# Attention: one reciprocal for the denominators of two heads

**Profile.** One profiled execution on the slowest core, in us unless ns is written; L12 is line 12 of the kernel. 1 busy time (PEld: TensorE's weight loads), 2 busy tenths in 40 slices (PEclk: granted clock), 3 DMA queues, 4 the chain that ended last, 5 costly groups with the idle time before them and its releaser, 6 DMA issues. The chain is left out here.

```text
span 3203.5 us, 38751 instructions
## 1 busy us (share of the span) xinstructions
PE 2964.9 (93%) x13974; PEld 2378.8 (74%) x13974; DVE 1489.3 (46%) x1693; ACT 1163.7 (36%) x1992; POOL 994.1 (31%) x560
## 2 busy tenths in 40 slices
PE   7998498989798799999999899999995999999998
PEld 5886365656566688888888777788874888888887
DVE  2001777777775444444456411433237344444553
ACT  3232676666664322222234323311114222222332
POOL 1221543343433222122256322122323122122553
PEclk9999699999999899999999899999997999999999
DMA  3100200000004121221355321412204121222653
GB/s 118 46 29 20 53 8 10 6 10 6 12 4 139 73 79 64 75 79 67 124 191 194 99 69 66 157 48 78 79 20 159 59 79 60 79 79 70 219 192 104
DMA packets 111314, 250.06 MB, mean 78 GB/s; under 512 B 40546, under 2 KB 57250, under 8 KB 103074
## 3 DMA queue, kind: packets, MB, share of 16 engines
q1 hardware_dynamic: 111140, 247.81, 22.6%
HBM read 195.42 MB, written 52.36 MB: 77 GB/s over the span
## 5 line engine op out<-in xcount | busy, mean ns | idle before, releaser
L529 DVE TENSOR_TENSOR down_p_lo<-down_raw_p,down_p_hi 128x512 fp32r<-128x512 f32 x88 | 208.9, 2383 | 202.7 <-ACT down_p_hi L438 202.7
L503 POOL TENSOR_TENSOR down_w_lo<-down_raw_w,down_w_hi 128x1024 fp32r<-128x1024 f32 x88 | 219.2, 2495 | 255.4 <-ACT down_w_hi L436 255.3
L1871 DVE TENSOR_TENSOR att_pT_lo<-banks,att_pT_hi 128x512 fp32r<-128x512 f32 (+1 forms) x296 | 203.1, 688 | 70.3 <-ACT att_pT_hi L1779 52.0
L297 PE MATMUL banks<-hT_hi,ffn_up_hia 128*128 128x512 f32 x704 | 219.0, 392 | 11.2 <-DVE ffn_up_loa L764 11.2
L752 DVE SCALAR_TENSOR_TENSOR ffn_conv_v<-banks,ffn_cw,ffn_conv_v 128x1023 f32<-128x1023 f32 x44 | 56.4, 1283 | 357.7 <-ACT ffn_conv_v L707 357.7
L1779 ACT ACTIVATE att_pT_hi<-banks 128x512 fp32r<-128x512 f32 (+1 forms) x296 | 176.6, 597 | 119.7 <-PE banks L1954 118.7
L598 PE MATMUL banks<-down_w_hi,down_p_hi 128*128 128x512 f32 x704 | 217.2, 390 | 2.0 <-DVE down_p_lo L529 2.0
L297 PE MATMUL banks<-hT_lo,ffn_up_hia 128*128 128x512 f32 x704 | 218.2, 391 | 0.0
L297 PE MATMUL banks<-hT_hi,ffn_up_loa 128*128 128x512 f32 x704 | 218.1, 391 | 0.0
L598 PE MATMUL banks<-down_w_lo,down_p_hi 128*128 128x512 f32 x704 | 216.9, 389 | 0.0
L297 PE MATMUL banks<-hT_hi,ffn_up_hib 128*128 128x512 f32 x704 | 216.8, 389 | 0.0
(11 more groups left out here) (277 smaller groups left out, 6680.6 us busy)
## 6 DMA issues: line engine op xcount, KB each, us to landing
down_raw_w<-in_ffn_w_down SPq DMA_DIRECT2D x88, 512.0 KB, 3.7
ffn_raw_upa<-in_ffn_w_up SPq DMA_DIRECT2D x22, 1024.0 KB, 5.8
ffn_raw_upb<-in_ffn_w_up SPq DMA_DIRECT2D x22, 1024.0 KB, 5.7
gated<-ffn_prod SPq DMA_DIRECT2D x44, 512.0 KB, 2.9
down_raw_p<-gated SPq DMA_DIRECT2D x88, 256.0 KB, 3.8
norm_x<-in_x SPq DMA_DIRECT2D x8, 1024.0 KB, 9.9
x_mid<-norm_x SPq DMA_DIRECT2D x16, 512.0 KB, 2.6
down_x<-x_mid SPq DMA_DIRECT2D x16, 512.0 KB, 7.9
```

The costliest lines, as they stand in the source:

```text
L297: last = nc.tensor.matmul(chip.banks[:, first_bank + half, :], w[:, k, :], h[:, k, half * HALF:(half + 1) * HALF], start=(k == 0 and j == ...
L503: self.nc.gpsimd.tensor_tensor(self.w_lo[s][:], self.raw_w[j % 2][:], self.w_hi[s][:].bitcast(F32), ALU.subtract).then_inc(self.w_lo_done, 1)
L529: self.nc.vector.tensor_tensor(self.p_lo[s][:], self.raw_p[j % 2][:], self.p_hi[s][:].bitcast(F32), ALU.subtract).then_inc(self.p_lo_done, 1)
L1871: nc.vector.tensor_tensor(pT_lo[n % 2][0:rows, :], banks[0:rows, 4 + n % 2, :], pT_hi[n % 3][0:rows, :].bitcast(F32), ALU.subtract).then_i ...
```

**Old kernel.**

| what | value |
|---|---|
| time, median of 3 | 3208.05 us (3201.88 to 3208.95) |
| profiled execution | 3205.18 us, its span 3203.5 us |
| whole span, busy | PE 2964.9 us (93%), DVE 1489.3 (46%), ACT 1163.7 (36%), POOL 994.1 (31%) |
| attention, 370 to 961 us (591 us) | PE 527.33, DVE 452.30, ACT 403.41, POOL 230.95 us busy, granted clock 0.95 |
| narrow jobs of the first group, 376 to 420 us (44 us) | PE 37.32, DVE 35.63, ACT 33.76, POOL 25.10 us busy, granted clock 0.86 |
| wider jobs, 420 to 470 us (50 us) | PE 49.52, DVE 39.02, ACT 33.10, POOL 17.60 us busy, granted clock 1.00 |

**Computes.**

```python
s = jnp.where(mask, q @ k.T * scale, NEG_BIG)
e = jnp.where(mask, jnp.exp(s - jnp.max(s, axis=-1, keepdims=True)), 0.0)
p = e / jnp.maximum(jnp.sum(e, axis=-1, keepdims=True), 1e-30)
o = o + gate[branch] * (p @ v)
```

**Change tried.** VectorE's step `invert` does nothing for an even head of a job. For an odd head it waits until that head's exponential is done, and makes one reciprocal of two columns, for the even and the odd head. The semaphore `inverted` counts pairs, and GpSimd waits for the pair of its head.

```diff
+    def head_pairs(g, c):
+
+        return g * (HEAD_JOBS // 2) + (c + 2)
+
...
                 for h in range(HPG):
                     m = J * HPG + h
-                    pool.wait_ge(inverted, heads(g, m))
+                    pool.wait_ge(inverted, head_pairs(g, m // 2))
                     pool.sem_inc(pool_go, 1)
                     at = prob[branch][:, h, 0:hi - lo]
                     nc.gpsimd.tensor_scalar(at, at, inv[:, m % 8:m % 8 + 1], gates[:, i, h, 1 + branch:2 + branch],
...
             def invert(J, h):
                 m = J * HPG + h
-                dve.wait_ge(expd, heads(g, m))
-                if m >= 8:
-                    dve.wait_ge(scaled, heads(g, m - 8))
-                nc.vector.reciprocal(inv[:, m % 8:m % 8 + 1], den[:, m % 8:m % 8 + 1]).then_inc(inverted, 1)
+                if h % 2:
+                    dve.wait_ge(expd, heads(g, m))
+                    if m >= 8:
+                        dve.wait_ge(scaled, heads(g, m - 8))
+                    nc.vector.reciprocal(inv[:, m % 8 - 1:m % 8 + 1], den[:, m % 8 - 1:m % 8 + 1]).then_inc(inverted, 1)
                 if m in beside_head:
                     beside_head[m]()
```

**After the run.** The changed kernel took 3216.46 us (median of 7, 3211.89 to 3217.7) where the kernel before, run beside it, took 3203.38 us (3201.88 to 3208.95). The changed kernel's median lies 0.46 us above the upper end of the stated range. The profiled execution took 3214.35 us, with a span of 3212.7 us against 3203.5.

The account below looks back on a forecast made before the run. TensorE was taken to bound the attention stage's middle, the loop of TensorE, ScalarE and VectorE its narrow jobs. 3208 - 3 (VectorE's freed time) + 5 (later scaling in narrow selected jobs) gave about 3210 us; predicted 3209 us, range 3202 to 3216.

Parts of the forecast that it names:

- the stated range: Predicted time of the changed kernel: 3202 to 3216 us around 3209 us.
- The likeliest outcome: Whole kernel: within 0.2% of before, chance 0.67; slower had 0.21 and faster by over 0.2% had 0.12.
- The sum: Whole kernel: 3208 us, less 3 us gained on VectorE, plus 5 us lost in narrow selected jobs, about 3210 us.
- Narrow selected jobs: 16 x 0.3 = 5 us lost: 4 narrow selected jobs in each of 4 groups: first scaling starts one maximum later, 0.3 us each, delaying TensorE's transposes.
- VectorE's freed time: 3 us gained: Attention stage: 128 fewer reciprocals free about 9 us of VectorE; about 3 us of TensorE's 15 us wait reaches the end.
- Wide jobs: the slack covers the second scaling: Wide jobs: a second scaling of 1.20 us ends at about 499.1, before the transposes at 499.24, so nothing is lost.
- TensorE's clock falls in the new gaps: Narrow selected jobs, in the slower case: the falling clock costs them another 0.3 us each.
- the way to 3226 us: Strongest slower case: all 32 selected jobs pay about 0.4 us, narrow ones another 0.3 us; slower had chance 0.21.

**Why the prediction was right about the direction and wrong about the size.**

The main cause: an even head may be scaled only after the odd one's exponential, and in one job of each group of heads TensorE already stood still for that scaling. (A job is four heads of one attention branch on one block of 128 queries, and this one is the fourth job of the selected branch, with 512 keys.) The gap in TensorE's work ahead of the job's first transposes grew from 2.65 to 4.05 us in each of the 4 groups. With the sharing in this job alone the kernel was slower by a ratio of 1.0023 (1.0014 to 1.0033, medians 3213.84 and 3204.61 us); with the sharing in all other jobs and not in this one its ratio was 0.9999 (0.9989 to 1.0009).

- **The likeliest outcome was no change (3209 us, 0.67), and it was slower by 0.32% (0.21% to 0.44%), which had 0.21.** The sum had the right sign, +2 us, and was too small by about 8 us of the 10. The sign is in part luck: it was the difference of a loss of 5 us and a gain of 3 us, the gain did not come, and most of the loss came from a job that the sum had not looked at.
- **Narrow selected jobs: 16 x 0.3 = 5 us lost.** This is the term that was mis-sized. The mechanism, GpSimd's later scaling, is right: with GpSimd's wait changed alone and all 256 reciprocals kept, the ratio was 1.0037 (1.0023 to 1.0052). But one job of 256 keys was read and its 0.3 us used for all four narrow selected jobs of a group (those of 128 to 512 keys). The jobs differ. After the change TensorE's wait for the scaling is nil at 128 keys, 0.30 us at 256 and 0.15 at 384, and the exponentials fall behind by about 0.65 us a group in these three together, 2.6 us in all. At 512 keys the gap grew by 1.39 us, 5.6 us in all, and the exponentials fell behind there by 6.9 us. That last gap stood in the trace before, 4 times 2.65 us, and was not looked at: it made 10.6 of the 15.0 us that the transposes stood idle. The profile named VectorE as its end, since the low part of a tile, which VectorE makes from the tile and its rounded high part, was done 0.08 us after GpSimd's scaling (413.35 and 413.27 us). A delay of either lengthens such a gap.
- **Why 1.39 us.** It is the sum of two delays, measured apart. With heads 24 and 25 alone sharing (the first two of the job), the gap was 3.30 us: GpSimd's low part of the keys starts 0.65 us later and VectorE's low part of the queries, next to it, took 2.50 in place of 1.85 us. With heads 26 and 27 alone it was 3.40 us: both are scaled after the last reciprocal, 2.43 us where one took 1.69. The prediction had costed the later scaling by its own length only, and nothing for what stands behind it in GpSimd's order.
- **VectorE's freed time: 3 us gained.** Not seen. The prediction took all 15.0 us that the transposes stood idle as waits for VectorE, where the profile names VectorE for 13.9, and 10.6 of these were that one gap, which a delay on GpSimd holds open just as well. With only the wide jobs sharing, 64 reciprocals removed, the ratio was 0.9996 (0.9986 to 1.0005).
- **Wide jobs: the slack covers the second scaling.** Right. Two scalings of 1.20 us from 496.64 us on end at 499.04 us, 0.20 us ahead of the transposes at 499.24 (the prediction wrote about 499.1). After, the timeline has them end at 499.17 + 2.38 = 501.55 us, 0.23 us ahead, and no wide job gained any lag (1.72 us at its first exponential, 1.74 at the last job's in the first group):

```profile
499.17 2.38 POOL L1814 TENSOR_SCALAR att_p_slc<-att_p_slc,att_inv,att_gates 128x1024 f32<-128x1024 f32 x2 [3.01 <-DVE att_inv L1860]
...
501.78 0.61 PE L1959 MATMUL banks<-ident,att_p_slc 128*128 128x128 f32 x4
```

- **TensorE's clock falls in the new gaps.** It was named only in the way to 3226 us, and it goes with a smaller part of the loss. In 10.5 us from the transposes on, the granted clock of the four groups was 0.71, 0.84, 0.84 and 0.84 before, and 0.77, 0.74, 0.71 and 0.86 after. Windows (length, PE, PEld, DVE, ACT, POOL busy, granted clock, share of DMA, GB/s), before and then after:

```profile
413.40:423.90 10.50, 10.50 (x45) 7.67 (x45) 7.13 (x16) 5.79 (x12) 3.29 (x4) 0.71 0.05 12
565.07:575.57 10.50, 10.50 (x53) 7.77 (x54) 7.93 (x18) 6.51 (x14) 3.86 (x5) 0.84 0.06 14
715.13:725.63 10.50, 10.50 (x53) 7.67 (x54) 7.96 (x18) 6.53 (x14) 3.88 (x5) 0.84 0.06 12
865.50:876.00 10.50, 10.50 (x53) 7.86 (x54) 7.92 (x18) 6.53 (x14) 3.85 (x5) 0.84 0.06 14
```

```profile
416.51:427.01 10.50, 10.50 (x48) 7.77 (x49) 6.46 (x13) 5.98 (x13) 3.04 (x4) 0.77 0.06 12
569.51:580.01 10.50, 10.50 (x46) 7.72 (x46) 6.47 (x13) 5.79 (x12) 3.03 (x4) 0.74 0.05 12
722.48:732.98 10.50, 10.50 (x45) 7.71 (x45) 6.28 (x13) 5.79 (x12) 3.04 (x4) 0.71 0.05 12
875.75:886.25 10.50, 10.50 (x54) 7.89 (x55) 7.08 (x14) 6.84 (x15) 3.03 (x4) 0.86 0.06 14
```

  The lag (how much later an exponential starts than in the kernel before) jumped by 0.8, 2.3, 2.6 and 1.2 us in these groups: 6.9 us, of which the gaps are 5.6. The other 1.3 us go with the clock. The eight traces (the kernel before, the changed one and the six experiments) hold 32 such groups. From these transposes to the first exponential of the next selected job they took 7.3 to 7.6 us in the 16 groups with a granted clock of 0.84 to 0.87 in that window, and 8.2 to 8.9 us in the 16 with 0.71 to 0.78. The low clock also comes with a short gap (3 of 12 groups where the gap was 2.6 to 2.7 us) and more often with the long one (10 of 12 groups at 4.0 to 4.1 us). No run held the clock fixed, so that the long gap brings the low clock is likely and not shown.

The loss of the profiled run is then 5.6 us in the four gaps, 1.3 us beside them, 2.9 us in the earlier narrow jobs (2.6 of it by the sharing), less 0.6 us between groups: 9.2 us, and its span grew by 9.2 us. That the two agree to a tenth is luck: the first exponential itself came 0.8 us later, and as much was regained behind the attention.

**What to carry to other kernels.**

Merging two small instructions also merges their waits: whoever needed the first result now waits for the second one's inputs. Before making such a pair, look for the places where an engine further down the chain (here TensorE, behind GpSimd) already stands idle, at every size of the loop and not at one. Read what ends that idle time with all its candidates: here the one not named was done only 0.08 us ahead of the one named. The count of removed instructions says little about the gain: here 128 reciprocals of 0.15 us gave back nothing that could be measured.

**What the runs showed of the hardware.**

- A reciprocal of 128x2 elements took 155 ns in the median, one of 128x1 153 ns.
- VectorE and GpSimd held each other up fully and not in part. VectorE's 64x1024 scalar_tensor_tensor, with both inputs in SBUF, took 1.22 us when it started first. Started at 409.78 us beside GpSimd's tensor_tensor (408.89 to 411.26 us) it took 2.56 us, that is to 1.08 us after GpSimd's end; started later beside it, in the kernel before, it took 1.85 us and again ended 1.08 us after it. GpSimd's scaling of 512 keys took 0.77 us alone and 1.69 us started 0.17 us behind such an instruction of VectorE. By the Trainium skill, page "SBUF — State Buffer", section "Who interferes with whom", a VectorE instruction with two SBUF inputs and a GpSimd instruction that reads SBUF share an interface, and the one that comes second blocks until the first is done. The trace agrees, with these numbers.
- That is how a delay of 0.65 us on GpSimd became a reciprocal 0.64 us later on VectorE: in the code no semaphore stands between the low part of the keys on GpSimd and that of the queries on VectorE.
